# Attention's value blocks later in even pairs and evicted in one instruction; first total of the recurrent tail two chunks later

## The edit

A block of values for two pairs is read out of its bank by one instruction over 256 columns instead of two over 128, on ScalarE in the prologue and on VectorE later. For this the pair of slots is always written in the bank's order, so pairs 4 and 5 exchange their slots (`V_SLOT`). In even pairs the value blocks start at step 6 instead of step 2, and the norms and some projections move by a step. In the recurrent tail the list of moments for the second tile begins with 16 empty ones instead of 12.

```diff
 PLAN = ["q00 q01",
         "k00 k01",
-        "v07 s0",
-        "v17 f0",
-        "t0 g0",
+        "s0",
+        "t0 f0 g0",
+        "",
         "q10 q11",
-        "k10 v26 k11",
-        "s1 v37 f1",
-        "",
+        "k10 v06 k11",
+        "s1 v17 f1",
+        "v27",
         "q20 t1 g1",
-        "q21",
+        "q21 v37",
         "k20 k21 v46",
         "",
         "s2 v57 f2",
+        "",
         "t2 q30 g2 q31",
-        "",
         "k30 k31 v66",
         "v77 s3 f3",
         "t3 g3",
...
+V_SLOT = (0, 1, 2, 3, 1, 0, 2, 3)
...
     # TensorE, weigh
-                pe.go(eng.matmul(m.bank[4][hs, a:b], m.V[:, i % 4, kt, hs], E[:, hh, a:b], start=first, stop=last and kt == kts[-1]))
+                pe.go(eng.matmul(m.bank[4][hs, a:b], m.V[:, V_SLOT[i], kt, hs], E[:, hh, a:b], start=first, stop=last and kt == kts[-1]))
...
     # in the program of each engine that has the tail of the recurrent block
-            moments += [("none",)] * (12, 0, 4)[t - 1] + norm_moments(t - 1)
+            moments += [("none",)] * (16, 0, 4)[t - 1] + norm_moments(t - 1)
...
     # ScalarE, prologue
     def value(kt):
         act.wait_ge("m_v", 0, kt)
-        for sl in range(2):
-
-            ins = act.go(eng.activation(out=m.V[:, sl, kt, :], in_=m.bank[6 + kt % 2][:, sl * 128:(sl + 1) * 128], func=AF.Copy))
-        ins.then_inc(*s.inc("a_v", 0, kt))
+        act.go(eng.activation(out=m.V[:, 0:2, kt, :], in_=m.bank[6 + kt % 2][:, 0:256].rearrange("p (s m) -> p s m", s=2), func=AF.Copy)).then_inc(*s.inc("a_v", 0, kt))
...
     # VectorE
     def value(p, kt, bank):
-        sa, sb = wa_of(1, p), wa_of(1, p + 1)
-        order = (p % 4, (p + 1) % 4) if sa < sb else ((p + 1) % 4, p % 4)
+        sl = p % 4
+        assert (wa_of(1, p) < wa_of(1, p + 1)) == (V_SLOT[p] < V_SLOT[p + 1])
         dve.wait_ge("m_v", p, kt)
-        for x, sl in enumerate(order):
-            ins = dve.go(eng.tensor_copy(out=m.V[:, sl, kt, :], in_=m.bank[bank][:, x * 128:(x + 1) * 128]))
-        ins.then_inc(*s.inc("v_v", p, kt))
+        dve.go(eng.tensor_copy(out=m.V[:, sl:sl + 2, kt, :], in_=m.bank[bank][:, 0:256].rearrange("p (s m) -> p s m", s=2))).then_inc(*s.inc("v_v", p, kt))
```

## The computation

```python
D_MODEL, SEQ, N_HEADS, HEAD_DIM, CHUNK, LEFT_CHUNKS = 1024, 2048, 16, 64, 64, 8

def rms_norm(x, gain):
    return x * rsqrt(mean(x * x, axis=-1) + 1e-6) * gain

def chunked_relpos_attention(h, w_in, q_gain, k_gain, rel_bias, w_out):
    q, k, v = split(h @ w_in, 3, axis=-1)
    q = rms_norm(q per head of 64, q_gain)
    k = rms_norm(k per head of 64, k_gain)
    # each chunk of 64 frames sees itself and the 8 chunks before it
    scores = einsum('bnqhd,bnkhd->bnhqk', q, k_band) * 64 ** -0.5 + bias
    probs = softmax(where(valid, scores, MASK_VALUE))
    out = einsum('bnhqk,bnkhd->bnqhd', probs, v_band)
    return out @ w_out

def rglru_block(h, ...):
    ...                                # conv, gates, scan, GeLU branch
    return y @ w_out                   # then x = x + this, and rms_norm(x) for the last SwiGLU
```

## Where the time went without the edit

| | before |
|---|---|
| median of 3 runs | 2539.46 us (2537.89 to 2665.1) |
| profiled execution | 2539.11 us |
| its span, slowest core | 2537.5 us (cores 2533.0 to 2537.5) |
| TensorE busy | 2472.2 us, 97% |
| VectorE, ScalarE, GpSimd busy | 1139.8, 806.2, 452.9 us |
| attention's steps | about 535 to 871 us |
| tail of the recurrent block | about 2030 to 2080 us |

### One profiled run, no edit

The page is one execution under the profiler, slowest core; times in us unless marked ns, Lnnn a source line. Parts: engine busy times, 40 slices in busy tenths (PEclk is TensorE's granted clock), DMA queues, the critical chain, the costliest instruction groups (busy, mean ns, idle before and its releaser), DMA issues.

```text
span 2537.5 us, 29923 instructions; the slowest of 8 cores (2533.0 to 2537.5 us)
## 1 busy us (share of the span) xinstructions
PE 2472.2 (97%) x11990; PEld 1100.2 (43%) x11990; DVE 1139.8 (45%) x1803; ACT 806.2 (32%) x1189; POOL 452.9 (18%) x459
## 2 busy tenths in 40 slices
PE   6999999989999999999999999999999999999999
PEld 2444444444443344444444444444433344444444
DVE  3243242646667643242335234143678761433423
ACT  5101102467778420101133110102488741011010
POOL 0100002422222710000032000002334551000000
PEclk9999999999999999999999999999999999999999
DMA  6512212111011132213112412311111114122123
GB/s 163 83 26 46 42 26 42 25 22 34 18 22 26 26 52 49 42 26 58 26 17 40 69 30 34 54 26 26 26 23 32 29 26 83 26 46 42 26 46 116
DMA packets 56090, 105.80 MB, mean 42 GB/s; under 512 B 4624, under 2 KB 5776, under 8 KB 55952
## 3 DMA queue, kind: packets, MB, share of 16 engines
q0 software_dynamic: 44288, 83.90, 20.2%
q1 hardware_dynamic: 11664, 19.99, 2.5%
HBM read 179.37 MB, written 8.39 MB: 74 GB/s over the span
## 4 chain that ended last, share of the span: by engine, by line
PE 85%; DVE 6%; issue 3%; ACT 2%; POOL 2%; DMA 1%; SPq 0%; POOLq 0%; ACTq 0%; DVEq 0%
PE psC L467 24%; PE psB L456 24%; PE psA L448 24%; PE psD L517 4%; PE psD L536 2%; PE psC L575 2%; DVE scr L1380 1%; PE psD L588 1%; PE psC L579 1%; DVE act L1354 1%; DVE h L1171 1%; POOL scr L1647 1%; PE psB L559 1%; DMA x<-xT 1%; PE psA L559 1%
## 5 line engine op out<-in xcount | busy, mean ns | idle before, releaser
L448 PE MATMUL psA<-h,wa 128*128 128x512 bf16 x2816 | 670.5, 380 | 4.8 <-DVE h L1171 4.2
L456 PE MATMUL psB<-h,wa 128*128 128x512 bf16 x2816 | 667.8, 380 | 0.0
L1186 DVE TENSOR_TENSOR act<-scr,psB 128x512 bf16<-128x512 bf16 x352 | 241.9, 688 | 941.0 <-PE psB L456 914.9
L881 ACT ACTIVATE scr<-psA 128x512 bf16<-128x512 f32 x352 | 210.2, 597 | 1387.1 <-PE psA L448 1387.0
L467 PE MATMUL psC<-act,wb 128*128 128x512 bf16 x2816 | 614.9, 379 | 0.0
L1195 DVE SCALAR_TENSOR_TENSOR x<-psC,x 128x512 f32<-128x512 f32 x512 | 354.1, 692 | 219.3 <-PE psC L467 219.3
L448 PEld LDWEIGHTS psA<-h,wa 128*128 128x128 bf16 x2816 | 275.7, 98 | 342.6 <-DVE h L1171 12.2
L456 PEld LDWEIGHTS psB<-h,wa 128*128 128x128 bf16 x2816 | 276.1, 98 | 333.9 <-issue 3.3
L467 PEld LDWEIGHTS psC<-act,wb 128*128 128x128 bf16 x2816 | 274.2, 98 | 334.2 <-DVE x L1195 74.0
L1515 POOL DMA_DIRECT2D wa<-ffn_win x88 | 62.5, 710 | 1050.3 <-PE psB L456 971.4
L1171 DVE SCALAR_TENSOR_TENSOR h<-x,cv,psD 128x512 bf16<-128x512 f32 x160 | 112.2, 741 | 34.9 <-ACT psD L860 34.9
(11 more groups left out here) (213 smaller groups left out, 1840.0 us busy)
## 6 DMA issues: line engine op xcount, KB each, us to landing
wa<-ffn_win POOLq DMA_DIRECT2D x88, 512.0 KB, 5.4
wb<-ffn_wout POOLq DMA_DIRECT2D x88, 256.0 KB, 6.0
x<-xT SPq DMA_DIRECT2D x32, 256.0 KB, 14.1
outT<-x SPq DMA_DIRECT2D x32, 256.0 KB, 2.5
wa<-attn_win POOLq DMA_DIRECT2D x8, 768.0 KB, 8.0
wa<-lru_win POOLq DMA_DIRECT2D x8, 512.0 KB, 5.4
scr<-bias_tab SPq DMA_DIRECT2D x8, 256.0 KB, 3.9
wb<-attn_wout POOLq DMA_DIRECT2D x6, 256.0 KB, 6.0
```

What stands on the lines that cost most here:

```text
L448: ins = pe.go(eng.matmul(m.bank[b], w[:, kc, 0:128], m.h[:, kc, cols(t)], start=kc == 0, stop=kc == NCH - 1))
L456: ins = pe.go(eng.matmul(m.bank[2 + b], w[:, kc, 128:256], m.h[:, kc, cols(t)], start=kc == 0, stop=kc == NCH - 1))
L881: act.go(eng.activation(out=m.sg[b], in_=m.bank[b], func=AF.Silu)).then_inc(*s.inc("a_silu", f, j, t))
L1186: dve.go(eng.tensor_tensor(out=m.slots[:, j % NSLOT, cols(t)], in0=m.sg[b], in1=m.bank[2 + b], op=ALU.mult)).then_inc(*s.inc("v_prod", f, ...
```

## On the chip

Change in run time: -0.43%.

The median of the kernel after is 2529.7 us, that of the kernel before 2540.8 us in the same series. Some executions of most kernels are a few per cent longer or more, with half of the cores at a lower granted clock; all medians from here on leave these out, and are then 2529.7 us after and 2539.6 us before. The ratio is 0.9957 with a 95% interval of 0.9945 to 0.9968, so the kernel after is faster by 11 us, with 8 to 14 us inside the interval (the two medians differ by 10). Its profiled execution took 2528.34 us, with spans of the cores from 2523.3 to 2526.8 us; TensorE is still busy for 97% of the span.

A forecast was written before the change was run, and what follows sets the result against it. TensorE was taken to bound the kernel, so only its standing or low-clock time could be won. The terms 8.2 + 1.0 + 0.5 - 1.6 + 2.4 = 10.5 us led from 2539.5 to 2529.0 us, range 2523.5 to 2535.0.

The forecast's parts named there:

- a stall on the weights of pair 3: Attention, third pair's first value block: ending TensorE's 5.7 us wait and 2.5 us lost at low clock wins 8.2 us.
- The block then comes after the weights have landed: Attention: four steps later, behind some 7 us of other TensorE work, the value block starts at about 546 us, without waiting.
- New waits in four even pairs: Attention, early steps: fewer value matmuls cover GpSimd's squares and ScalarE's normalisations; 0.4 us lost per pair, 1.6 us in all.
- The strongest rival of the prediction: Even pairs wait over 3 us each, denser norms delay the last adds 2 us; 2542 us, no separate chance given.
- The shorter evictions: Value-block copies: a shorter ScalarE queue in the prologue wins 1.0 us, shorter VectorE copies perhaps 0.5 us.
- The recurrent tail, 2.4 us: Second total, two chunks later, arrives after GpSimd's parts are ready; its waits of 2.1 and 0.8 us give 2.4 us.
- VectorE's denser norms: Recurrent tail, last tile: norms reach VectorE more densely, so the gain is counted as 2.4 us instead of 2.9.

## Review

### Why the prediction was right, and which terms were off

The prediction said 2529.0 us with a range of 2523.5 to 2535.0, by a sum of five terms worth 10.5 us. Measured were 2529.7 us, 11 us under the kernel before (ratio 0.9957, interval 0.9945 to 0.9968). Most of the gain is one stall of TensorE, on weights that were requested too late, and the low clock behind it: pair 0 of attention, where it stood, takes 5.8 us less in the median core. This largest term and its mechanism were right. That the sum came so near is partly luck: terms were off both ways, and some of the gain lies in stretches that the change doesn't touch.

**Main cause, a stall on the weights of pair 3: right.** The prediction read that the first value block of the third pair waits 5.7 us for weights requested only just before, and that the clock is low behind the wait. Pair 0 took 46.8 us in the median core before (44.0 to 48.8) and 41.1 us after in every core, 5.8 us less. With the new order of fillers in pair 0 alone it took 41.15 us and the kernel was 5 us faster (2 to 8). With the old order put back in pair 0 alone it took 46.4 us, and the ratio to the kernel before rose from 0.9957 to 0.9992, about 9 us (4 to 13).

The predicted 8.2 us, 5.7 of stall and 2.5 of lost clock, were sized from the page of one core. On that core pair 0 did shrink from 48.8 to 41.1 us, by 7.7, new waits included. But the wait itself was 3.5 us on one core and 6.0 on another before:

```profile
PE psD L536 <- DMA wa<-attn_win: 3.5, 1, 3.5
```

```profile
PE psD L536 <- DMA wa<-attn_win: 6.0, 1, 6.0
```

These are cores 2 and 7, waits of TensorE from 530 to 560 us. On core 2 no low clock followed:

```profile
536.00:542.00 6.00, 2.46 (x14) 1.11 (x15) 3.16 (x5) 1.41 (x2) 2.33 (x2) 1.00 0.84 169
542.00:548.00 6.00, 6.00 (x42) 2.61 (x40) 2.87 (x8) 4.04 (x7) 0.00 (x0) 1.00 0.00 0
```

Pair 0 took 44.0 us there, so without its stall 40.4. An estimate of what the low clock cost on the other seven cores is what their pair 0 took beyond 40.4 us and their own stall: 1.3 to 2.7 us, and 2.7 on the core of the page, where 2.5 were predicted. As the time is that of the slowest core, a size read there is a fair guess, but it isn't the gain of every core.

**The block then comes after the weights have landed: right, with a small margin.** Predicted was about 546 us on a core that requests the weights at 534.87, 11.1 us after the request. On the slowest core of the kernel after the request stands at 531.84 and the block at 542.83, 11.0 us later. The weights of pair 3 landed 7.5 to 10.0 us after their request on its eight cores. With the single eviction alone, attention's requests on the slowest core took 7.9 to 12.0 us to land, so on another occasion the block may have to wait again.

**What was missed: the same stall, smaller, in pairs 2 and 4.** Their first value blocks need the weights of pairs 5 and 7. The core that I read showed no such wait, but five others of the same execution did, core 7 most (TensorE's waits from 600 to 800 us, kernel before):

```profile
PE psD L536 <- DMA wa<-attn_win: 2.6, 2, 1.8
```

With the new order in pair 0 alone, five of eight cores waited there, up to 1.7 us at a time. With it in all even pairs none did, and the median time was 2532.4 us against 2535.0 us (intervals of the ratios overlap). The spread of the cores shrank as well: before, the slowest core was on average 3.5 us above the mean core (2539.0 and 2535.5 us), after the change 1.6 us (2527.7 and 2526.1 us).

**New waits in four even pairs, 0.4 us each: too dear.** With the new order in all even pairs, pairs 2 and 4 lost 0.26 us each in the median core, but pair 6 won 0.50 us. Pair 6 has no value blocks to move, only the shifted norms and projections, so the predicted loss had no ground there. TensorE's waits for VectorE ahead of the weighing did grow, from 2.6 us in three to 3.8 us in six on most cores. In pairs 2, 4 and 6 together the predicted 1.2 us came to nothing. In pair 0 the new order took 41.15 us against the 40.4 us that the old one takes without its stall, an estimated loss of 0.7 us where 0.4 were predicted; in the kernel after, TensorE waits there 1.02 us for GpSimd's square. The strongest rival of the prediction, over 3 us of such waits in each of four pairs and a time of 2542 us, is far from all of these.

**The shorter evictions: 1.0 us on ScalarE was too much, 0.5 us on VectorE about right.** The single eviction alone shortened the prologue by 0.28 us and the seven pairs that have fillers by about 0.6 us beside pair 0. One instruction saves 166 ns over two on ScalarE, but what TensorE waits 2.9 us for in the prologue (3.2 before) is mostly not the copy itself. Its longest wait before, 1.7 us, is for a copy that stands behind two activations of the norms and the bias's exponentials on ScalarE, which the change doesn't touch:

```profile
516.27 1.03 ACT L924 ACTIVATE rstd<-psC 128x1024 f32<-128x1024 f32 x1
517.33 1.06 ACT L926 ACTIVATE rstd<-rstd 128x1024 f32<-128x1024 f32 x1
518.30 0.89 ACT L953 ACTIVATE scr<-scr,dc 128x256 bf16<-128x256 f32 x2
519.09 0.76 ACT L943 ACTIVATE wb<-psD 128x128 bf16<-128x128 f32 x4
```

**The recurrent tail, 2.4 us: the step that failed.** The prediction took a wait of 2.9 us for GpSimd at the second total as won, less half a microsecond. With the tail's edit alone that wait went, and the third total, which had waited 0.3 us, waited 2.7 us (1.9 and 0.8). Before, on core 3:

```profile
2066.18 0.38 PE L426 MATMUL psD<-sqr,ones 128*128 128x512 bf16 x1
2066.82 0.39 PE L428 MATMUL psD<-sqr,ones 128*128 128x512 bf16 x1 [0.26 <-POOL sqr L1548]
```

The edit moves the first and the second total two chunks later, but not the third: the last tile deals out the moments that are left evenly over its chunks, two per chunk before and three after, and the third total stands behind the third chunk in both. What had hidden its wait was the earlier one: TensorE now runs some 3 us ahead, while GpSimd starts to write the third total's two parts only 0.9 us earlier (31.6 instead of 32.5 us after the second tile's first add), as its input hangs on VectorE's adds. Still the last add came 1.6 us earlier. With the third total one chunk later, its wait fell from 2.7 to 1.0 us and GpSimd's parts stayed where they were, so it is TensorE's arrival and not GpSimd's order that makes the wait. The half microsecond taken off for VectorE's denser norms has no support in this: that run deals out four moments per chunk of the last tile, and its last add came earlier still, at 42.5 us.

On half of the cores the moved wait also carried a low clock behind it, as the second total's wait had on six before. Kernel after, slowest core, window and timeline:

```profile
2054.00:2058.00 4.00, 3.29 (x8) 1.17 (x9) 2.17 (x4) 2.23 (x4) 0.66 (x1) 0.60 0.00 0
```

```profile
2047.97 1.25 PE L683 MATMUL psA<-act,wa 128*128 128x512 bf16 x5
2049.05 0.59 PE L683 MATMUL psA<-act 128*128 128x512 bf16 x2
...
2055.06 2.34 PE L683 MATMUL psB<-act,wa 128*128 128x512 bf16 x5
2057.19 1.06 PE L683 MATMUL psB<-act 128*128 128x512 bf16 x2
```

The same five matmuls take 1.25 us ahead of the wait and 2.34 us behind it: 2.4 and 1.2 GHz. From start to start a matmul of 512 columns takes 216 ns ((2049.05 - 2047.97) / 5, the next group starting at 2049.05) and then 426 ns ((2057.19 - 2055.06) / 5). The Trainium skill, "TensorE: Matmul & The Clock Gate", section "Wait — 56ns, not 53.3ns?", gives 215.7 and 426.7 ns for these two levels; the trace agrees. In the tail this makes 45.3 us of 43.6 (45.0 on one of the four cores).

**Sum.** Over the cores at full clock the mean span fell from 2535.5 to 2526.1 us, by 9.3. The parts alone gave 6.6 (order in all even pairs), 1.3 (single eviction) and 1.1 us (tail), 9.0 together. The rest up to 11 us is the smaller spread of the cores. In the two profiled executions the mean core fell by 10.0 us: 5.7 in pair 0, 0.5 in the other pairs, 0.3 in the prologue and 1.7 in the tail, which is 8.2 us where the prediction had 10.5. The rest lies in stretches that the change doesn't touch, 1.3 us of it ahead of the first recurrent add.

### To carry to other kernels

- A filler that needs a transfer should be placed by the time of its request plus the longest landing seen on any core, not by where there is room. Here it comes 11.0 us after the request, and the longest landing of that transfer in the kernel after was 10.0 us. Look at the wait on every core: the slowest one sets the time, and a stall that the page's core doesn't show can be there on others.
- A stall of TensorE costs its own length and, where one follows, the half clock behind it. Here that was 1.3 to 2.7 us on seven cores and nothing on the eighth, so read both on every core.
- Before a wait is booked as won, ask what the engine meets next when it comes earlier. Where the producer doesn't get earlier too, the wait moves to the next product.

### What the hardware showed that was not expected

The stretch from the third SwiGLU to the first recurrent add, which no line of the change touches, was 219.5 us in the median core before and 217.8 us after. What differs is the granted clock: in the kernel before a low-clock stretch of 3.4 or 6.8 us lies at the start of the recurrent block on all eight cores, after on four, and only for 3.4 us. It was long in the kernels with the single eviction alone and with the tail alone as well (219.7 and 219.5 us) and in between with the new orders (218.6 us). The run with the old order back in pair 0, and the one with the third total a chunk later, which has no stall, gave 217.9 to 219.9 and 217.8 to 219.7 us on cores 0 to 3. Counted over the profiled executions of all eight kernels, the long stretch of 6.8 us was there on 23 of the 32 cores with the stall on the weights of pair 3, and on 5 of the 32 without it. This speaks for a part of the missing stall, 1,290 us earlier, and against chance alone; how it would act so much later stays open.
